# Five more places for the weight stream from the last value units on, and the modulation chunks taken out of the last unit

### Which function is being tuned?

```python
def reference(x, c, w_ada, ...):
    silu_c = jax.nn.silu(c)
    mod = silu_c @ w_ada[l] + b_ada[l]                       # 2048 -> 6 * 2048
    sh1, sc1, g1, sh2, sc2, g2 = jnp.split(mod, 6, axis=-1)
    h = modulate(rms_norm(x, norm1_w[l]), sh1, sc1)
    rq, rk, rv, rg, dq, dk, dv = jnp.split(h @ w_in[l], split_pts, axis=-1)
    ...                                                      # rotary embedding of queries and keys
    y_ret = group_norm(retention_chunkwise(rq_h, rk_h, rv_h, log_gamma)) * ret_gn_w[l] * jax.nn.silu(rg)
    y_dif = rms_norm_head(diff_attention(dq_h, dk_h, dv_h, lam)) * diff_subln_w[l] * (1.0 - lam_init)
    mixed = jnp.concatenate([y_ret, y_dif], axis=-1) @ w_out[l]
    x = x + g1[:, None, :] * mixed
    h2 = modulate(rms_norm(x, norm2_w[l]), sh2, sc2)
    x = x + g2[:, None, :] * (jnp.square(jax.nn.relu(h2 @ w_mlp1[l])) @ w_mlp2[l])
    return rms_norm(x, final_norm_w)
```

### Which lines change?

The phases rv0, rk1 and rv1 get 3, 4 and 0 modulation chunks a quarter in place of 2, 3 and 2; the sum stays 96. The places over the spent keys, values and outputs open as before, but the one over the queries and `prob` (`DIF_PLACE`) opens as soon as rv0's first quarter is done. Four new places lie over the part of `h` that rv1 has read: two open after its first quarter and two after its second, and each takes one chunk only, as tensors of the tail come to lie there. `head_sq` moves into `prob` and `mask`. The model of times in `ring_places` gets other constants, so the order of the places changes for the whole stream. The loads of the second decay table and of `x_own` move a few chunks.

```diff
-PHASES = (..., ("rv0", "rg0", 2), ("rk1", "rg1", 3), ("rv1", None, 2))
+PHASES = (..., ("rv0", "rg0", 3), ("rk1", "rg1", 4), ("rv1", None, 0))
...
-LATE_PLACES = (("rv1", 3), ("out", 1), ("out", 1), ("out", 8), ("out", 8))
+SILU_PLACE = RING
+KEY_PLACE, VALUE_PLACE, Y_PLACE, DIF_PLACE = (SILU_PLACE + 1 + n for n in range(4))
+H_PLACES = tuple(range(LATE_RING, LATE_RING + 4))
+PLACES = LATE_RING + len(H_PLACES)
+H_PLACE_UNIT = {place: ("rv1", n // 2) for n, place in enumerate(H_PLACES)}
+OPENED = {("rv0", 0): (DIF_PLACE,), ("rv1", 0): H_PLACES[:2], ("rv1", 1): H_PLACES[2:],
+          ("out", 1): (KEY_PLACE, VALUE_PLACE), ("out", 8): (Y_PLACE,)}
...
 def ring_places():
-    took = {"first": 3.6, "dq0": 1.0, "out": 0.8, "up": 0.8, "down": 0.8}
-    free, before, used = [0.0] * RING, [None] * LATE_RING, [0] * LATE_RING
+    never = 1.0e9
+    free, before, used = [0.0] * RING + [never] * (PLACES - RING), [None] * PLACES, [0] * PLACES
...
-        landed = max(landed + 1.0, free[place])
+        landed = max(landed + 3.1, free[place] + 6.0)
         if stage == "mod":
-            vector = free[place] = max(vector, landed) + 0.8
-        elif stage in OWN_UNITS[1:]:
-            free[place] = max(tensor - 2.0, landed + 1.5)
+            vector = max(vector, landed) + 2.5
+            free[place] = vector
+            if i == N_MOD - 1:
+                free[SILU_PLACE] = vector
         else:
-            tensor = free[place] = max(tensor, landed + 1.5) + took.get(stage, 4.6)
+            vector = max(vector, landed) + 2.3
+            if stage in OWN_UNITS[1:]:
+                free[place] = max(tensor - 7.0, landed + 6.5)
+            else:
+                took = 11.5 if stage == "first" else 12.5 if stage == "rv1" else 16.5 if stage in UNITS[len(OWN_UNITS):] else 2.5
+                tensor = free[place] = max(tensor, landed + 4.5) + took
         before[place], used[place] = s, used[place] + 1
-        free += [tensor] * LATE_PLACES.count((stage, i))
+        if place in H_PLACES:
+            free[place] = never
+        for opened in OPENED.get((stage, i), ()):
+            free[opened] = tensor
     return at, stood, last
...
+        h_places_at = ExitStack()
+        h_ring = sb("h_ring", [P128, len(H_PLACES), CHUNK], F32, h_places_at)
+        h_places_at.close()
+        h_places_at = ExitStack()
+        h_ring_lo = sb("h_ring_lo", [P128, len(H_PLACES), CHUNK], F32R, h_places_at)
+        h_places_at.close()
...
+        def head_sq(group):
+            return (prob if group == 0 else mask)[0:OWN, 0:GW]
...
                 elif SLOT[s] == SILU_PLACE:
                     sp.wait_ge(dot_done, N_MOD)
-                elif SLOT[s] > SILU_PLACE:
+                elif SLOT[s] == DIF_PLACE:
+                    sp.wait_ge(prob_turned, NDIF)
+                elif SLOT[s] in H_PLACES:
+                    sp.wait_ge(chunk_done, done_of(*H_PLACE_UNIT[SLOT[s]]))
+                elif SLOT[s] in (KEY_PLACE, VALUE_PLACE):
                     sp.wait_ge(o_done, 4)
-                    if SLOT[s] > SILU_PLACE + 2:
-                        sp.wait_ge(y_flipped, 3)
+                elif SLOT[s] == Y_PLACE:
+                    sp.wait_ge(y_flipped, 3)
...
-                if STREAM[s] == ("rv1", 2):
+                if STREAM[s] == ("out", 0):
                     sp.wait_ge(strips_ready, NDIF + GH)
                     sp.dma_start(decay_sb[:], decay[1]).then_inc(decay_landed, 16)
-                if STREAM[s] == ("out", 8):
+                if STREAM[s] == ("out", 12):
                     sp.wait_ge(chunk_done, UNIT_END["rv1"])
                     sp.dma_start(x_own[:], x_own_in).then_inc(x_own_landed, 16)
                 load(s)
...
             def value_unit(unit, own, group, queries, dot_first=False):
...
-                    if not dot_first:
+                    if not dot_first and len(a) > 0:
                         dot(a[0])
...
-                    dot(a[1])
+                    if len(a) > 1:
+                        dot(a[1])
```

More of the change, by code:

```diff
@@ L62 @@
 COLUMNS = {"rq": 0, "rk": 1024, "rv": 2048, "rg": 3072, "dq": 4096, "dk": 5120, "dv": 6144}
-PHASES = (("dk1", "dq1", 3), ("dv1", "rq0", 3), ("rk0", "rq1", 3), ("rv0", "rg0", 2), ("rk1", "rg1", 3), ("rv1", None, 2))
+PHASES = (("dk1", "dq1", 3), ("dv1", "rq0", 3), ("rk0", "rq1", 3), ("rv0", "rg0", 3), ("rk1", "rg1", 4), ("rv1", None, 0))
 OWN_UNITS = ("dq0", "dq1", "rq0", "rq1", "rg0", "rg1")
@@ L179 @@
 HI_SLOT, HI_FREED = hi_places()
-SILU_PLACE = RING
 BLOCK_TILES = 4
@@ L260, in block_kernel @@
         prob = sb("prob", [P128, TOK], F32, heads_phase)
-        head_sq = sb("head_sq", [OWN, GW], F32, heads_phase)
         heads_phase.close()
@@ L282, in block_kernel @@
         tail_phase = ExitStack()
-        late_hi = sb("late_hi", [P128, LATE_NHI - NHI, CHUNK], F32R, tail_phase)
+        mix_sb = sb("mix_sb", [P128, D], F32, tail_phase)
+        h2_pk = sb("h2_pk", [P128, KT, 2, OWN], F32R, tail_phase)
+        x1 = sb("x1", [P128, KT, OWN], F32, tail_phase)
+        wide = sb("wide", [P128, KT, OWN], F32, tail_phase)
+        up_sb = sb("up_sb", [P128, 2, GW], F32, tail_phase)
+        u_pk = sb("u_pk", [P128, 2, 4, 2, OWN], F32R, tail_phase)
         x_own = sb("x_own", [P128, KT, OWN], F32, tail_phase)
@@ L286, in block_kernel, with place @@
         y_pk = sb("y_pk", [P128, KT, 2, OWN], F32R, tail_phase)
[L287 to L291, removed]
+        late_hi = sb("late_hi", [P128, LATE_NHI - NHI, CHUNK], F32R, tail_phase)
         relu = sb("relu", [P128, 4, OWN], F32, tail_phase)
         usq = sb("usq", [P128, 4, OWN], F32, tail_phase)
-        u_pk = sb("u_pk", [P128, 2, 4, 2, OWN], F32R, tail_phase)
         tail_phase.close()
+        h_places_at = ExitStack()
[4 more added lines that the diff above has]
+        h_places_at.close()
         sb("h_region", [P128, KT, H_COLS])
-        def place(slot, early, late, last):
-            return early[:, slot] if slot < RING else last[:] if slot == SILU_PLACE else late[:, slot - SILU_PLACE - 1]
+        def place(slot, early, silu, late, over_h):
+            if slot < RING:
+                return early[:, slot]
+            return silu[:] if slot == SILU_PLACE else late[:, slot - KEY_PLACE] if slot < LATE_RING else over_h[:, slot - LATE_RING]
         def ring(s):
-            return place(SLOT[s], early_ring, late_ring, silu_ring)
+            return place(SLOT[s], early_ring, silu_ring, late_ring, h_ring)
         def w_lo(w):
-            return place(SLOT[S_AT[WEIGHTS[w]]], early_lo, late_lo, silu_lo)
+            return place(SLOT[S_AT[WEIGHTS[w]]], early_lo, silu_lo, late_lo, h_ring_lo)
         def w_hi(w):
@@ L313, in block_kernel @@
         MIX = [bank[4], bank[5], bank[7], bank[0]]
+        def head_sq(group):
+            return (prob if group == 0 else mask)[0:OWN, 0:GW]
         def ret_bank(r):
             return OWN_BANK if r >= GH and r % 2 == 1 else SCORES
-        landed = [sem(f"landed{i}") for i in range(LATE_RING)]
+        landed = [sem(f"landed{i}") for i in range(PLACES)]
         c_landed, vec_landed, const_landed, lam_landed = sem("c_landed"), sem("vec_landed"), sem("const_landed"), sem("lam_landed")
@@ L835, in square_heads @@
                 cols = group_columns(group)
-                nc.scalar.activation(head_sq[:], y[:, cols], ACT.Square, scale=1.0 / 16 if group < 2 else 1.0)\
+                nc.scalar.activation(head_sq(group), y[:, cols], ACT.Square, scale=1.0 / 16 if group < 2 else 1.0)\
                     .then_inc(head_sq_ready, 1)
@@ L1128, in head_variance @@
                 dve.wait_ge(head_sq_ready, group + 1)
-                nc.vector.reduce_sum(head_sum[:], heads_view(head_sq[:]), AX_X).then_inc(head_summed, 1)
+                nc.vector.reduce_sum(head_sum[:], heads_view(head_sq(group)), AX_X).then_inc(head_summed, 1)
                 dve.wait_ge(head_summed, group + 1)
```

### What did one profiled run look like?

The page is one execution under the profiler, slowest core; times in us unless marked ns, Lnnn a source line. Parts: engine busy times, 40 slices in busy tenths (PEclk is TensorE's granted clock), DMA queues, the critical chain, the costliest instruction groups (busy, mean ns, idle before and its releaser), DMA issues.

```text
span 1016.9 us, 9079 instructions; the slowest of 8 cores (999.4 to 1016.9 us)
## 1 busy us (share of the span) xinstructions
PE 847.6 (83%) x3520; PEld 654.9 (64%) x3520; DVE 794.4 (78%) x661; ACT 488.4 (48%) x420; POOL 42.8 (4%) x28
## 2 busy tenths in 40 slices
PE   2478798999989999999999887788877677776767
PEld 2367676777867877878778666656655455544546
DVE  3789888776888877967695597788877777777776
ACT  5122226323333324442232665677666666666664
POOL 0112220000010000100001010000000000000000
PEclk9988888888988989888988996999999999999997
DMA  9999999789899998879998699999999999999992
GB/s 286 309 340 332 340 338 337 246 270 340 267 320 338 338 341 281 299 261 296 328 321 315 213 327 343 342 329 336 344 344 332 342 341 330 343 345 343 333 344 114
DMA packets 45225, 319.93 MB, mean 315 GB/s; under 512 B 4992, under 2 KB 5376, under 8 KB 6656
## 3 DMA queue, kind: packets, MB, share of 16 engines
q1 hardware_dynamic: 44048, 316.69, 92.5%
q10 hardware_dynamic: 1136, 2.67, 0.9%
HBM read 318.82 MB, written 0.52 MB: 314 GB/s over the span
## 4 chain that ended last, share of the span: by engine, by line
issue 41%; PE 35%; DMA 10%; DVE 9%; ACT 4%; SPq 1%; DVEq 0%; POOLq 0%; POOL 0%; ACTq 0%
DMA early_ring<-stream 10%; PE bank L434 7%; PE bank L425 4%; PE bank L420 4%; PE bank L421 4%; DVE early_ring L1030 4%; PE bank L439 4%; PE bank L475 3%; DVE early_lo L1023 2%; PE bank L706 2%; ACT early_hi L792 2%; PE bank L532 2%; PE bank L658 1%; PE bank L495 1%; PE bank L517 1%
## 5 line engine op out<-in xcount | busy, mean ns | idle before, releaser
L1023 DVE TENSOR_TENSOR early_lo<-early_ring,early_hi 128x2048 fp32r<-128x2048 f32 x102 | 233.1, 2289 | 93.1 <-ACT early_hi L792 92.7
L792 ACT ACTIVATE early_hi<-early_ring 128x2048 fp32r<-128x2048 f32 x102 | 195.3, 1915 | 193.6 <-DMA early_ring<-stream 129.7
L1030 DVE CUSTOM_DVE_ANT_0 early_ring<-early_ring,silu_c,vec 128x2048 f32<-128x2048 f32 x96 | 224.0, 2346 | 4.5 <-DMA early_ring<-stream 4.5
L434 PE MATMUL bank<-early_hi,h 128*128 128x512 f32 x512 | 146.1, 433 | 32.1 <-ACT early_hi L792 29.3
L434 PEld LDWEIGHTS bank<-early_hi,h 128*128 128x128 f32 x512 | 106.1, 211 | 61.6 <-ACT early_hi L792 33.1
L420 PE MATMUL bank<-h,early_hi 128*128 128x512 f32 x224 | 97.6, 436 | 2.2 <-ACT v_tok L806 2.2
L1023 DVE TENSOR_TENSOR early_lo<-early_ring,late_hi 128x2048 fp32r<-128x2048 f32 x36 | 81.9, 2289 | 15.9 <-ACT late_hi L792 15.9
L421 PE MATMUL bank<-h,early_hi 128*128 128x512 f32 x224 | 93.3, 417 | 0.0
L1023 DVE TENSOR_TENSOR late_lo<-late_ring,late_hi 128x2048 fp32r<-128x2048 f32 x35 | 79.4, 2288 | 11.3 <-ACT late_hi L792 11.3
L439 PE MATMUL bank<-early_lo,h 128*128 128x512 f32 x256 | 74.6, 416 | 2.7 <-DVE early_lo L1023 2.7
L425 PE MATMUL bank<-h,early_lo 128*128 128x512 f32 x256 | 75.2, 419 | 1.9 <-DVE early_lo L1023 1.9
(11 more groups left out here) (171 smaller groups left out, 1122.0 us busy)
## 6 DMA issues: line engine op xcount, KB each, us to landing
early_ring<-stream SPq DMA_DIRECT2D x238, 1024.0 KB, 14.2
late_ring<-stream SPq DMA_DIRECT2D x46, 1024.0 KB, 28.7
silu_ring<-stream SPq DMA_DIRECT2D x12, 1024.0 KB, 28.2
x_sb<-x_t SPq DMA_DIRECT2D x4, 1024.0 KB, 14.9
silu_c<-c_row ACTq DMA_DIRECT2D x1, 1024.0 KB, 9.9
rot_sb<-rot ACTq DMA_DIRECT2D x1, 512.0 KB, 17.9
decay_sb<-decay ACTq DMA_DIRECT2D x1, 512.0 KB, 25.0
rot_sb<-rot SPq DMA_DIRECT2D x1, 512.0 KB, 14.7
```

The lines of the kernel that those rows point to most:

```text
L434: pe.matmul(banks[tb][:], h[:, k, part + tb * P128:part + (tb + 1) * P128], hi[:, at:at + GW], start=k == 0 and part == H_HI, stop=False)
L792: nc.scalar.activation(w_hi(w), ring(s), ACT.Copy).then_inc(hi_ready, 1)
L1023: nc.vector.tensor_tensor(w_lo(w), ring(s), w_hi(w).bitcast(F32), ALU.subtract).then_inc(lo_ready, 1)
L1030: nc.vector.tensor_tensor_reduce(slot, slot, silu_c[:], 1.0, vec[:, V_B + a:V_B + a + 1], ALU.mult, ALU.add, mod[:, a:a + 1]).then_inc(dot ...
```

### How fast was the old version?

| what | before |
|---|---|
| median of 3 runs (lowest to highest) | 1019.25 us (1016.15 to 1022.12) |
| profiled execution: its own time, its span | 1018.86 us, 1016.9 us |
| spans of the 8 cores | 999.4 to 1016.9 us |
| busy TensorE matmul, weight load | 847.6 us (83%), 654.9 us (64%) |
| busy VectorE, ScalarE | 794.4 us (78%), 488.4 us (48%) |
| read from HBM | 318.82 MB, 314 GB/s over the span |
| packets of the stream's queue, share of 16 engines | 92.5% |
| chunk loads in the 7 places: count, median from issue to landing | 238, 14.2 us |

### Faster or slower?

Slower: a run takes 5.0% more time than it did.

| what | before | after |
|---|---|---|
| median (lowest to highest), us | 1020.1 (1016.15 to 1022.12) | 1068.59 (1067.85 to 1076.67) |
| ratio after to before, 95% interval | | 1.0498 (1.0438 to 1.0559) |
| profiled execution: its own time, its span, us | 1018.86, 1016.9 | 1076.67, 1074.7 |
| busy matmul, VectorE, ScalarE, us | 847.6, 794.4, 488.4 | 870.2, 793.6, 486.8 |
| stream's queue, share of 16 engines | 92.5% | 86.3% |

Medians are over all runs, and ratios leave out the slow ones, in which one die of four cores shows a longer span at a lower granted clock (0.80 against 0.96 in a run of the kernel before that took 1047.8 us).

What follows compares the result with a forecast made beforehand. It took TensorE to bound phases up to 563 us and the full stream to set the pace from 580 us. A gain of 3 to 4 us against about 1 us of stalls summed to -3 us: 1016 us, range 1007 to 1024.

Steps and rivals of the forecast that it cites:

- The new order of places may shift the earlier stages either way by 2 us: In stages ahead of the gain around rv1's end, reordered places were given up to 2 us either way, not counted in the sum.
- the phases up to the end of rv1: Up to 563 us, TensorE was said to have no gap while DMA engines idle for want of places (0.84, 289 GB/s).
- four more dots in rv0: In rv0, four added dots of 2.35 us on VectorE, already busy 22.30 of 25 us, were to cost about 1 us of stalls.
- strongest way to the other side: VectorE and stream cannot feed rv0 and rk1 with eight more modulation chunks: 9 us exposed, near 1026 us; slower had chance 0.19.
- the larger lead: At rv1's end, some 13 out chunks in SBUF instead of 8; most given back as the stream stands from near 620 to 632 us.
- 15 us of stream that five chunks are worth: About 5 more out chunks loaded by rv1's end would gain 15 us if all of it reached the kernel's end.
- the forecast for this part: After the stream's stand before the first up chunk is done, 3 to 4 us of the lead's gain was to remain.

### Why was the prediction wrong?

The main cause of the 5% is the order in which the stream uses its places. Some loads must wait until VectorE has taken a modulation chunk (its dot), because they go into that chunk's place or stand in the queue behind a load that does. The new constants in the small model that fixes the order made loads wait for chunks that were mostly 3 to 5 loads older, where it had mostly been 5 to 7, and TensorE and the stream then idled side by side: in rk1 TensorE stood 18 of 86.7 us, with the DMA engines 78% busy. Three runs show it. The new constants put alone into the kernel before took it from 1012.0 to 1067.7 us (one run). The changed kernel with the old constants took 1.013 times the kernel before in place of 1.0498. And the changed kernel with its new constants, but with the rule that from the unit dq0 to the first out chunk no load may follow a modulation chunk of the last five loads into its place, took 1.0112 times.

Point by point:

- "The new order of places may shift the earlier stages either way by 2 us" is the step that failed. The order was worth about 3.7% (1.0498 less 1.013), some 37 us; in the kernel before, without the other changes, the same constants cost 55.7 us, so the parts do not simply add up. The prediction gave no working for these 2 us, as if the constants only tuned the same order. They made another order. By the old constants a quarter of five chunks takes 5.0 of the model's units of time to load and 4.6 on TensorE; by the new ones it takes 15.5 us and 16.5 us. Where TensorE is the longer, the model holds the places of weights for longer (9 to 14 loads in rk0, before 8 and 11), and the modulation chunks turn over in the few that are left, as the model frees theirs 2.5 us after landing or after VectorE's work ahead. In the kernel the dot stands in VectorE's program behind a split that waits for ScalarE, 7.35 us in a quarter of rk1. Worked out from the code and not run: with 15.0 in place of 16.5 the distances in rk0 are 5 to 7 again, and with 5.0 in place of 2.5 for the dot they are 7 to 9. The list of places, which follows from the code without any run, would have shown distances of 3 and 4 in rk0, where nothing else changed; rk0 went from 67.3 to 81.0 us.
- The prediction took the phases up to the end of rv1 as ones in which the stream idles for want of places, from one stretch with the DMA engines at 0.84. In rk0 of the kernel before they were full (1.00), and TensorE too (66.55 of 67.30 us), so there was no slack there to take a worse order.
- In the changed kernel the loads lost time by late issue, not by a slow stream. In rk1 a load landed 8.6 us (median) after its issue and the DMA engines were 78% busy; in the kernel before it took 9.8 us at 89%, and with the old constants in the changed kernel 12.1 us at 100%. The shorter time fits a queue that runs empty. The shortest landing in the changed rk1 was 5.2 us, against 3.08 us a chunk in a full stream at 340 GB/s. The Trainium skill, "SBUF — State Buffer", section "The DMA setup-cost knee", puts a fixed cost of about 2 us on every transfer, mostly its completion. As an estimate from that figure, 3.08 and 2 make 5.1 us, if the pace of the full stream holds none of this cost; the shortest landing here is close to it, but no run shows a load by itself.
- The prediction's four more dots in rv0, priced at about 1 us of stalls, had the right sign and the wrong size. With the chunks moved and the order mended, rv0 took 64.1 us in place of 60.2 before and 59.7 with the places alone. Its 20 chunks at 3.08 us are 62 us of stream, where TensorE was busy for 58 us; VectorE was busy for 59 us, and no run tells which of the two held it up. For rk1 the sum had nothing, and it took 71.3 us in the best run with the moved chunks, in place of 66.1 before and 65.1 with the places alone, with the DMA engines full at 341 GB/s: 24 chunks at 3.08 us are 74 us of stream, where TensorE is busy for 65 us. The prediction looked at VectorE's load for rv0, and not at the stream's in rk1, where six chunks a quarter are more than a quarter of TensorE's work covers. Together the moved chunks are worth about 1.6% (1.013 less 0.9967), some 16 us; moved alone into the kernel before, without the new places, they cost 2.5%. The prediction's strongest way to the other side named these two units, with 9 us and a whole time some 7 us over the kernel before. With the order mended the kernel took 10.5 and 10.9 us more than the kernel before on the same chip, so this rival had the right units and a bit over half of the size (9 of some 16 us); most of the loss in the changed kernel came from the order.
- That most of the larger lead is given back before the first up chunk agrees with the profiles. In the changed kernel the 12 places were full before the first up chunk was done, and the DMA engines fell to 0.63 and 0.33 over the 20 us ahead of it, where they had been full. With the five places alone they fell to 0.42 over 10 us there, and stood about 4 us in place of 9 around the end of rv1. Of the 15 us of stream that five chunks are worth, the stretch from the end of rv1 to the end gained 3.1 us in the changed kernel (450.3 in place of 453.4 us) and nothing with the places alone (453.3 us). These are single profiles, and those of all kernels with the new places gave 445.5 to 453.3 us. The five places alone made the kernel 0.33% faster (0.9944 to 0.9991), 3.4 us, where the forecast for this part was 3 to 4 us; as the profile does not show these 3 us in that stretch, the agreement may be luck.

Two things stay open. rk1 with the moved chunks took 71.3 us with the old constants and 78.9 us with the rule for all loads, at about the same distances; how far ahead the stream was when rk1 began was not measured. And a rule that kept only the key and value weights out of the places of recent modulation chunks gave back nothing (1.0494). That the loads of own weights and modulation chunks also stood too close is shown by the wider rule, but not which of the two matters.

### What carries over to other kernels?

When a fixed table decides which buffer each load takes, and loads issue in order, print for each load how many loads lie between it and the youngest consumer that it must wait for, directly or through the queue, and compare it before and after; constants of a planning model are a change of their own. Read idle time of the stream beside idle time of the engine that it feeds: both at once, as here in rk1 (18 of 86.7 us of TensorE, DMA engines at 0.78), point to loads that are issued too late, and the next question is what each load waits for. Truer constants do not promise a better order: the new ones, 16.5 us on TensorE against 15.5 us of loads, lie nearer to the measured unit (67.3 us for 20 chunks of 3.08 us) than the old ones, 4.6 against 5.0, and gave the worse order. Work moved out of a stage that has slack must be priced where it goes, on every limit there, the stream too. A larger lead is worth only what the next stall with full buffers leaves of it.

### What did the runs show of the hardware that was not expected?

Longer gaps of TensorE did not go with one direction of its granted clock. With the moved chunks and the old constants, TensorE had gaps of 6 to 7 us in rv0 and rk1 and a granted clock of 1.00 and 0.98 there, where the kernel with the places alone had next to no gaps and 0.93 and 0.95; its matmuls were busy 57.51 in place of 58.89 us in rv0. In the changed kernel the gaps were larger, 11 and 18 us, and the clock was 0.87 and 0.91, with 65.81 us of busy matmul in rv0. With the rule for key and value weights the gaps were as large, 11 and 18 us, and the clock was 0.93 and 0.96. These are single profiles of different cores, and what sets the clock apart was not tested.
